# Expert weights loaded as whole gate and up matrices, with spare slots for the odd pairs' gates

## The edit

The gate and up matrices are loaded whole, the down matrices still in halves, and the semaphores count whole products of gate and up. In stages one and three (l is 0 and 2) the gate matrices of the odd pairs get two slots of their own, in SBUF that is free during these stages (a part of the arena, and hh); the gates of pair 1 are loaded ahead of the stage's loop, and from then on the gates of pair i + 2 are loaded after the gate product of pair i, ahead of the up and down matrices of pair i + 1. The token parts that the gather reads move out of these places. The loop takes two pairs in one turn, and in stages one and three the gate product of the last pair stands ahead of the down product of the pair before it. The core of the diff:

```diff
@@ -236,12 +236,15 @@
         lnb = sq[:, :].rearrange("p (a b c) -> p a b c", a=2, b=2)
         oT = hh[:, :, S:2 * S]
         ymix = hh[:, :, 0:S]
+        by_part = lambda a: a.bitcast(BF16).rearrange("p (n t k c) -> p n t k c", n=a.shape[1] // D, t=TT, c=P)
         halves = ymix.bitcast(BF16).rearrange("p k (n c) -> p n k c", c=P)
-        lowest = arena[:, 12420:13444].bitcast(BF16).rearrange("p (t k c) -> p t k c", t=TT, c=P)
-
-        def tok_part(n, t):
-
-            return lowest[:, t] if n == 2 else halves[:, 2 * n + t]
+        lowest, top, lower = by_part(arena[:, 12420:13444]), by_part(sq[:, 512:1536]), by_part(arena[:, 12544:14592])
+
+        def tok_part(l, n, t):
+
+            if l == 1:
+                return lowest[:, 0, t] if n == 2 else halves[:, 2 * n + t]
+            return top[:, 0, t] if n == 0 else lower[:, n - 1, t]
 
         def K(at, n=P, rows=P):
             return cst[0:rows, at:at + n]
@@ -305,8 +308,9 @@
             MOE.append({n: sem(f"{n}_{l}") for n in (
                 "pick_ready", "gathered", "sel_a", "sel_b", "gate_ps", "gate_ready", "spread_ps", "up_ps",
                 "hid_ready", "hid_turned", "hidT_ready", "down_ps", "y_top", "y_rest", "comb_ps", "added")})
-            MOE[l]["done"] = ((MOE[l]["gate_ps"], 2), (MOE[l]["up_ps"], 2), (MOE[l]["down_ps"], 3))
-            MOE[l]["full"] = [[sem(f"{n}_full{h}_{l}") for h in range(2)] for n in ("gate", "up", "down")]
+            MOE[l]["done"] = (MOE[l]["gate_ps"], MOE[l]["up_ps"], MOE[l]["down_ps"])
+            MOE[l]["full"] = [[sem(f"{n}_full{h}_{l}") for h in range(parts)] for n, parts in (("gate", 1), ("up", 1), ("down", 2))]
+            MOE[l]["full_odd"] = [sem(f"odd_gate_full_{l}")] if l != 1 else None
 
 
         def columns(w, n):
@@ -423,6 +427,18 @@
         block = ctx.enter_context(nc.Block())
 
 
+        R8 = [ring[s][:, :].rearrange("p (k n) -> p k n", k=KT) for s in range(NSLOT)]
+        R4 = [ring[s][:, :].rearrange("p (k n) -> p k n", k=FT) for s in range(NSLOT)]
+        spare_slots = (view(8448, KT, CHUNK), hh[:, :, :])
+        DOWN_STEPS = 3
+
+        def expert_slot(l, a, m, is_odd):
+
+            s = moe_slot(l, a, m)
+            if m == 0 and l != 1 and is_odd:
+                return spare_slots[a]
+            return (R4 if m == 2 else R8)[s]
+
         @block.sync
         def _(sp):
             turn = make_turn()
@@ -444,22 +460,44 @@
             fenced = set()
             more_rounds = [None] * 3
 
-            def expert(l, a, m, e, h):
-                s = moe_slot(l, a, m)
-                w = (GATE_W, UP_W, DOWN_W)[m][l]
-                n = (FT if m == 2 else KT) // 2
-                src = w[bass.ds(e, 1)].rearrange("a (p k) n -> p (a k) n", p=P)
-                dst = ring[s][:, :].rearrange("p (k n) -> p k n", k=2 * n)
-                sp.dma_start(dst[:, h * n:(h + 1) * n, :], src[:, h * n:(h + 1) * n, :]).then_inc(MOE[l]["full"][m][h], 16)
-
-            def pair_loads(l, i, before):
-
-                for m in range(3):
-                    done, steps = MOE[l]["done"][m]
-                    for h in range(2):
-                        sp.wait_ge(done, before * steps - (steps - 1 if h == 0 else 0))
-                        for a in range(2):
-                            expert(l, a, m, 2 * i + a, h)
+            def expert(l, a, m, i, is_odd):
+
+                dst = expert_slot(l, a, m, is_odd)
+                n = (FT if m == 2 else KT)
+                src = (GATE_W, UP_W, DOWN_W)[m][l][bass.ds(2 * i + a, 1)].rearrange("a (p k) n -> p (a k) n", p=P)
+                parts = MOE[l]["full_odd"] if m == 0 and l != 1 and is_odd else MOE[l]["full"][m]
+                n //= len(parts)
+                for h, part in enumerate(parts):
+                    sp.dma_start(dst[:, h * n:(h + 1) * n, :], src[:, h * n:(h + 1) * n, :]).then_inc(part, 16)
+
+            def both(l, m, i, is_odd=0):
+                for a in range(2):
+                    expert(l, a, m, i, is_odd)
+
+            def following(l, i, is_odd, gates):
+
+                gate, up, down = MOE[l]["done"]
+                if gates and l != 1:
+                    sp.wait_ge(gate, i + 1)
+                    both(l, 0, i + 2, is_odd)
+                if l == 1:
+                    sp.wait_ge(gate, i + 1)
+                    both(l, 0, i + 1)
+                sp.wait_ge(up, i + 1)
+                both(l, 1, i + 1)
+                sp.wait_ge(down, DOWN_STEPS * i + DOWN_STEPS)
+                both(l, 2, i + 1)
+
+            def further(l, r, i, is_odd):
+
+                gate, up, down = MOE[l]["done"]
+                at = r * (EXPERTS[l] // 2) + i + EXPERTS[l] // 2
+                sp.wait_ge(gate, at if l == 1 else at - 1)
+                both(l, 0, i, is_odd)
+                sp.wait_ge(up, at)
+                both(l, 1, i)
+                sp.wait_ge(down, DOWN_STEPS * at)
+                both(l, 2, i)
 
             def load_hybrid():
                 sp.wait_ge(s_added, 16)
@@ -479,23 +517,30 @@
                         sp.wait_ge(used, value)
                         if l == 2 and m + a == 0:
                             sp.wait_ge(update_ps, 4)
-                        for h in range(2):
-                            expert(l, a, m, a, h)
-                with sp.Fori(1, E // 2) as i:
-                    pair_loads(l, i, i)
+                        expert(l, a, m, 0, 0)
+                if l != 1:
+                    sp.wait_ge(out_proj, 16 * l + 16)
+                    both(l, 0, 1, 1)
+                with sp.Fori(0, E // 4 - 1) as j:
+                    following(l, 2 * j, 0, True)
+                    following(l, 2 * j + 1, 1, True)
+                following(l, E // 2 - 2, 0, False)
                 sp.wait_ge(n_ready, turn(n_ready))
                 more = sp.value_load(nit[0:1, 1:2], min_val=0, max_val=ROUNDS - 1)
                 with sp.If(more > 0):
                     with sp.Fori(0, more) as r:
-                        with sp.Fori(0, E // 2) as i:
-                            pair_loads(l, i, r * (E // 2) + i + E // 2)
+                        with sp.Fori(0, E // 4) as j:
+                            further(l, r, 2 * j, 0)
+                            further(l, r, 2 * j + 1, 1)
                 more_rounds[l] = more
 
             def after_experts(l, n, loads):
 
                 for k in range(NSLOT):
-                    done, steps = MOE[l]["done"][k // 2]
-                    sp.wait_ge(done, more_rounds[l] * (EXPERTS[l] // 2 * steps) + EXPERTS[l] // 2 * steps)
+                    steps = (1, 1, DOWN_STEPS)[k // 2]
+                    early = 1 if k < 2 and l != 1 else 0
+                    sp.wait_ge(MOE[l]["done"][k // 2],
+                               more_rounds[l] * (EXPERTS[l] // 2 * steps) + (EXPERTS[l] // 2 * steps - early))
                     fenced.add(n + k - NSLOT)
                     if k < loads:
                         load(n + k)
@@ -1030,24 +1072,26 @@
                     for k in range(4 * part, 4 * part + 4):
                         for n in range(3):
                             for t in range(TT):
-                                last = mm(b[part][:, cols(k % 4)], tok_part(n, t)[:, k, :], pick_part[:, t, :],
+                                last = mm(b[part][:, cols(k % 4)], tok_part(l, n, t)[:, k, :], pick_part[:, t, :],
                                           start=(n + t == 0), stop=(n == 2 and t == TT - 1))
                     last.then_inc(M["gathered"], 1)
 
-                def project(i, m):
-
+                def project(j, is_odd, m):
+
+                    i = 2 * j + is_odd
                     for k in range(KT):
-                        if k % 4 == 0:
-                            pe.wait_ge(M["full"][m][k // 4], 32 * i + 32)
+                        if k == 0 and (m == 1 or l == 1):
+                            pe.wait_ge(M["full"][m][0], 64 * j + 32 * is_odd + 32)
+                        elif k == 0:
+                            pe.wait_ge(M["full_odd"][0] if is_odd else M["full"][0][0], 32 * j + 32)
                         if m == 0 and k == 0:
                             pe.wait_ge(M["sel_a"], i + 1)
                         if m == 0 and k == 4:
                             pe.wait_ge(M["sel_b"], i + 1)
                         for a in range(2):
-                            last = mm(b[2 + m][half(a), :], x_sel[:, k, half(a)], R8[moe_slot(l, a, m)][:, k, :],
+                            last = mm(b[2 + m][half(a), :], x_sel[:, k, half(a)], expert_slot(l, a, m, is_odd)[:, k, :],
                                       start=(k == 0), stop=(k == KT - 1))
-                        if k % 4 == 3:
-                            last.then_inc(M["up_ps" if m else "gate_ps"], 1)
+                    last.then_inc(M["up_ps" if m else "gate_ps"], 1)
 
                 def spread_out(i):
 
@@ -1093,12 +1137,13 @@
                 pe.wait_ge(n_ready, l + 1)
                 if l == 1:
                     summed_squares(28)
```

(41 more changed lines are left out.)

## The program it belongs to

```python
out = jnp.zeros_like(t)
for e in range(N_EXPERTS):
    he = jax.nn.silu(t @ w_gate[e]) * (t @ w_up[e])
    out = out + gates[:, e:e + 1] * (he @ w_down[e])
...
def expert_block(args):
    xb, e = args
    return (jax.nn.silu(xb @ w1[e]) * (xb @ w3[e])) @ w2[e]
```

## The kernel as it stood

| | before |
|---|---|
| time, median of 3 runs | 1598.32 us (1597.41 to 1599.08) |
| profiled execution, own time | 1605.66 us |
| profiled execution, span | 1603.9 us |
| PE busy | 1514.8 us (94%) |
| VectorE / ScalarE busy | 599.2 us (37%) / 417.7 us (26%) |
| bytes moved by DMA | 535.35 MB, mean 334 GB/s |
| chain that ended last | PE 66%, DMA 26%, VectorE 3% |

### Its profile

How to read it: one execution, slowest core, us unless ns; L and a number is a source line. 1 busy time by engine, 2 the same in 40 slices (tenths; PEclk the granted TensorE clock), 3 DMA queues, 4 the chain that set the end, 5 groups by cost and what they waited for, 6 DMA issues and landing times.

```text
span 1603.9 us, 24144 instructions
## 1 busy us (share of the span) xinstructions
PE 1514.8 (94%) x9543; PEld 836.0 (52%) x9543; DVE 599.2 (37%) x1383; ACT 417.7 (26%) x956; POOL 62.6 (4%) x79
## 2 busy tenths in 40 slices
PE   7999999999999999999998999889999999999997
PEld 3665664444446647544443866557554444434433
DVE  3453552322354263533323165433433322332232
ACT  1142331212132433412111433353212121121121
POOL 0000010000010001100000044001000000000000
PEclk9999989999999999999999999799999999999999
DMA  9998779999999778799999300612799999999995
GB/s 353 351 337 299 299 294 423 422 422 422 422 384 342 281 296 320 314 422 422 422 422 408 120 1 1 255 60 93 288 421 422 422 422 422 422 422 423 422 422 241
DMA packets 122474, 535.35 MB, mean 334 GB/s; under 512 B 11023, under 2 KB 14953, under 8 KB 73266
## 3 DMA queue, kind: packets, MB, share of 16 engines
q1 hardware_dynamic: 122002, 534.40, 83.1%
q10 hardware_dynamic: 416, 0.17, 0.0%
HBM read 533.48 MB, written 1.06 MB: 333 GB/s over the span
## 4 chain that ended last, share of the span: by engine, by line
PE 66%; DMA 26%; DVE 3%; ACT 2%; issue 1%; SPq 1%; POOL 0%; DVEq 0%; POOLq 0%; ACTq 0%
PE pair L1047 17%; DMA ring<-in_w_dram 16%; DMA ring<-in_moe_w_gate_dram 8%; PE bank L769 7%; PE pair L1071 4%; PE bank L1071 3%; PE pair L1149 3%; PE bank L666 3%; PE bank L1033 2%; PE bank L863 2%; PE bank L1085 2%; PE bank L776 2%; PE pair L745 2%; DMA ring<-in_a_w_qkv_dram 1%; PE bank L1149 1%; PE bank L1024 1%
## 5 line engine op out<-in xcount | busy, mean ns | idle before, releaser
L1047 PE MATMUL pair<-ring,arena 128*64 128x512 f32 x2048 | 455.5, 595 | 30.4 <-DMA ring<-in_w_dram 21.6
L1047 PEld LDWEIGHTS pair<-ring,arena 128*64 128x64 f32 x2048 | 140.8, 137 | 313.3 <-issue 271.1
L2432 DVE SCALAR_TENSOR_TENSOR xT<-bank,mod,xT 128x256 f32<-128x256 f32 x180 | 75.9, 477 | 171.5 <-PE bank L1085 171.5
L1071 PE MATMUL pair<-ring,arena 128*64 128x512 f32 x512 | 127.1, 619 | 2.1 <-ACT arena L1772 2.1
L1071 PE MATMUL bank<-ring,arena 128*64 128x512 f32 x512 | 121.1, 593 | 0.0
L769 PE MATMUL bank<-hh,ring 128*128 128x256 f32 x512 | 117.3, 386 | 2.0 <-DMA ring<-in_a_w_qkv_dram 2.0
L769 PEld LDWEIGHTS bank<-hh,ring 128*128 128x128 f32 x512 | 96.8, 192 | 24.2 <-issue 8.6
L2418 DVE SCALAR_TENSOR_TENSOR arena<-sq,arena,pair 128x512 f32<-128x512 f32 x32 | 35.6, 1113 | 175.6 <-PE pair L1047 175.6
L1772 ACT ACTIVATE arena<-pair 128x512 f32<-128x512 f32 x32 | 19.1, 597 | 266.7 <-PE pair L1109 266.7
L2426 DVE TENSOR_TENSOR arena<-pair,arena 128x512 f32<-128x512 f32 x32 | 22.1, 692 | 159.9 <-ACT arena L1778 159.9
L1033 PE MATMUL bank<-arena,hh 128*128 128x128 bf16 x928 | 81.0, 219 | 0.2 <-DVE arena L2296 0.2
(11 more groups left out here) (419 smaller groups left out, 1891.3 us busy)
## 6 DMA issues: line engine op xcount, KB each, us to landing
ring<-in_w_dram SPq DMA_DIRECT2D x192, 1024.0 KB, 23.1
ring<-in_moe_w_gate_dram SPq DMA_DIRECT2D x64, 1024.0 KB, 17.4
ring<-in_moe_w_up_dram SPq DMA_DIRECT2D x64, 1024.0 KB, 17.9
ring<-in_moe_w_down_dram SPq DMA_DIRECT2D x64, 1024.0 KB, 18.4
ring<-in_ada_w_dram SPq DMA_DIRECT2D x24, 2048.0 KB, 17.2
ring<-in_w_mod_dram SPq DMA_DIRECT2D x12, 2048.0 KB, 12.3
ring<-in_a_w_qkv_dram SPq DMA_DIRECT2D x6, 2048.0 KB, 20.3
ring<-in_b_w_qkv_dram SPq DMA_DIRECT2D x6, 2048.0 KB, 19.9
```

What stands on the lines that cost most here:

```text
L1047: last = mm(b[2 + m][half(a), :], x_sel[:, k, half(a)], R8[moe_slot(l, a, m)][:, k, :], start=(k == 0), stop=(k == KT - 1))
L1071: last = mm(b[5 + n][half(a), :], hidT[:, f, half(a)], R4[moe_slot(l, a, 2)][:, f, n * 512:(n + 1) * 512], start=(f == 0), stop=(f == FT - 1))
L2432: last = stt(xT[:, k, :], (sums_last if last_pair else sums)[r][:, k % 2 * S:(k % 2 + 1) * S], mod[:, l, G2 + k:G2 + k + 1], xT[:, k, :], ...
```

## A guess before measuring

Each expert stage was taken to start bound by the PE and end bound by the DMA queue. Stages one, two and three summed as -3 +7 -3, or +1 us: 1599 us, range 1593 to 1604.

## Measured

The edit cost 0.71% of the run time.

| | before | after |
|---|---|---|
| time, median of 7 runs | 1599.08 us (1597.34 to 1602.79) | 1610.59 us (1607.59 to 1618.59) |
| ratio, 95% interval | | 1.0071 (1.0056 to 1.0086) |
| profiled execution, own time | 1605.66 us | 1607.59 us |
| profiled execution, span | 1603.9 us | 1605.8 us |
| PE busy | 1514.8 us (94%) | 1509.4 us (94%) |

A forecast was written before the change was run, and what follows sets the result against it.

The forecast's parts named there:

- the head start: Stages one and three: the second pair's gates, 4.19 MB or 9.9 us of queue, load in the idle time at the start.
- The queue lies dry at the start of a stage.: In the 40 us around each stage's start the DMA idles 9 to 12 us, all six slots being full.
- It starts again only after a whole gate product, 3.5 us later.: Stage start: with whole matrices the queue resumes only after a whole gate product, 3.5 us later.
- In stages one and three the last byte lands about 6.5 us earlier, and the end comes with it, less 3.5 us of tail.: Stages one and three: 9.9 us of queue saved, restart 3.5 us later, 3.5 us given back; each keeps about 3 us.
- The tail: Stage end: the 6.95 us last up product waits for all 4.19 MB, and two down halves follow; 3.5 us lost.
- The sum's 3.6 us for half a down product: Stage end: after the last up product and turning, two down halves of 3.6 us follow where one did.
- Stage two, without spare slots, loses 7 us.: Stage two: 3.5 us of later queue start and 3.5 us at the end, about 7 us lost.
- The last gate ahead of a down product is worth nothing.: Last gate product moved ahead of a down product: moves PE work that the queue hides, gaining nothing.
- The other side: Stage two's queue not held by the first gate product, or its end hidden: about 1593 us; faster by over 0.2%, 0.32.

## Review

### Why the prediction was wrong

The prediction was 1599 us, no change: about 3 us gained in each of stages one and three by the head start, 7 us lost in stage two by whole matrices. Measured were 1610.59 us against 1599.08 us, and every stage lost about 3 us. **The cause of the loss is that gate and up are loaded, waited for and given back whole: with this part alone the kernel took 1609.58 us against 1598.21 us, 11.4 us more, and the rest of the change, taken together, brought nothing: what the spare slots gained was lost again by the queue's order and the hoisted gate product (1597.78 us with the gates queued later and without the hoist).**

- *The queue lies dry at the start of a stage.* Right. It moved nothing from 1128 to 1136 us before the change, and the spare slots filled much of this time: the bytes in the 40 us around the start of stage three went from 287 to 369 GB/s.
- *It starts again only after a whole gate product, 3.5 us later.* Right in size: bytes flow 8 us after the stage's first gate product begins, before 5 us. It is a matter of the gates alone: with only the gates whole it was 8.1 us, with only the up matrices whole 4.7 us. Loading only the gates whole cost 20.2 us, only the up matrices 8.4 us.
- *In stages one and three the last byte lands about 6.5 us earlier, and the end comes with it, less 3.5 us of tail.* This is the step that failed. In its own terms whole matrices were to cost 7 us in each of three stages, 21 us, and the head start was to give back 9.9 us twice; measured were 11.4 us and nothing (1610.59 us with the rest of the change, 1609.58 us without). The step took the end of the stage for that of the queue. The gates of pair i + 2 were put ahead of the up matrices of pair i + 1, but the PE uses them after these: the 9.9 us of head start lie in SBUF as gates, and the PE waits for up instead. Behind the last such wait of stage three stand two pairs' products, a chain of 48 us on the PE, during which the queue even stands still for 7 us. With the last gate product put back behind the down product, the last weights landed 9 us earlier in the stage than before the change, and the last product ended at the same point of the stage, 460.5 us in against 460.2. With the gates also queued behind the down matrices from pair 2 on, the kernel took 1597.78 us, 12.8 us less than the whole change, 8.0 of them by the order alone: that is where the expected gain had gone.
- *The tail: the last up product starts only when all of the up matrices are there, half a product later.* Right in size, at the wrong product. In stage three the last up product waits for nothing, neither before the change nor with whole matrices alone; the last wait for the queue is for the last gates. With whole matrices alone these were all there 0.9 us earlier in the stage than before, but 32 matmuls of their product stood behind that wait and not 16, 7.0 us of work instead of 3.6, and at the lower clock of this execution even 8.7. The sum's 3.6 us for half a down product fits by luck: it is the row of a quarter, eight of 32 matmuls, at a granted clock of 0.52, and at the full clock half a product takes 3.5 us.
- *Stage two, without spare slots, loses 7 us.* Right in kind, too large: 3.3 us in the profile of the change, and 2.8, 3.0 and 6.6 us in those of three more kernels with the same stage two. Two things were left out: whole matrices shorten a pair by 0.3 us of queue (29.82 to 29.53 us), at most 2 us over seven pairs by this estimate, and the granted clock differs from execution to execution: the first quarter of the last down product took 3.57 us at 0.51 in the profile of before and 1.94 us at 1.00 in that of the change.
- *The last gate ahead of a down product is worth nothing.* Wrong: it cost some 3 to 5 us (1605.79 us without it). In stage three it began only after a wait of 0.74 us for ScalarE, and it took away the product that covers the evacuation ahead of combine, where the PE then waited 1.18 us. The last down matrices also had to wait for their slots behind it, but that cost nothing: they were there at 1581.7 us, and their product waited for ScalarE until 1584.59 us.
- *The other side* was given as a faster kernel at 1593 us; the side that came, slower by more than 0.2%, had a chance of 0.28 and no sum of its own.

The Trainium skill, Perfetto Trace Analysis, section DMA Optimizations, says both that larger DMAs use the memory's bandwidth better and that splitting may let work start sooner, the second for DMA engines that are mostly idle. The runs here agree with the first (a pair took 29.53 us in transfers of 2 MB for gate and up, 29.82 us in transfers of 1 MB, 1% less) and go beyond the second: with the queue at a share of 1.01 for most of each stage, halves were still worth 11.4 us, because starts and ends of stages and the giving back of slots hang on the first half.

### What to carry to other kernels

Extra buffers are worth what they hold: load into them what the consumer needs next, and check the order of the queue against the order of use, or the wait only moves to another matrix. Before a head start of the queue is counted as time, list the consumer's own work behind its last wait; where that work is longer than the rest of the queue, the last byte doesn't matter. The grain of a transfer is also the grain at which a slot comes free and work begins, and it is paid at the start and end of every stage, while a larger transfer here saved 1%.

### What the runs showed of the hardware

Behind a single wait of 2 us the granted clock fell, but not each time. With whole matrices one wait of 2.1 to 2.2 us stands where two of 0.9 and 1.2 us stood with halves, and about every second product behind it took 8.8 us instead of 7.1 (five of eight in stage three with whole gate and up alone). The stretches around such a product, with whole gate and up alone (the column after the five engines is the granted clock):

```profile
1556.00:1568.50 12.50, 10.70 (x86) 5.36 (x84) 4.47 (x8) 3.84 (x9) 0.00 (x0) 1.00 1.01 431
1568.50:1572.50 4.00, 3.70 (x10) 1.21 (x12) 0.69 (x1) 0.50 (x1) 0.00 (x0) 0.57 1.01 430
1572.50:1577.50 5.00, 5.00 (x24) 1.49 (x20) 0.00 (x0) 0.00 (x0) 0.00 (x0) 1.00 0.98 418
```

The PE ran at 2.4 GHz, waited 2.1 us for gates, and then had a mean of 0.57 over 4 us, most of it at 1.2 GHz. The Trainium skill, TensorE: Matmul & The Clock Gate, Part 1, tells of these two levels and that the clock falls when the PE has been idle; the trace agrees on the levels. The product at 1544.98 us after the change followed a wait of 2.15 us and took 7.09 us, and even the longest wait for expert weights in these runs, 3.62 us for the last gates with the gates queued in the order of need, was not followed by a fall:

```profile
1559.40 0.64 PE L1097 MATMUL pair<-arena 128*64 128x512 f32 x1 [3.62 <-DMA hh<-in_w_dram]
```

```profile
1556.00:1560.00 4.00, 0.60 (x4) 0.33 (x6) 1.98 (x3) 1.21 (x3) 0.00 (x0) 1.00 0.96 410
1560.00:1564.00 4.00, 4.00 (x22) 1.36 (x20) 0.00 (x0) 0.00 (x0) 0.00 (x0) 1.00 1.04 440
```

So the length of the wait alone doesn't decide it here. Where the PE waits for the queue in every pair a fall costs little, as the next wait is shorter by as much (behind a product of 8.78 us 0.40 us instead of 2.1); at the last pair of a stage it is 1.7 us lost.
